# One hybrid backbone layer: eight low parts of weight chunks on GpSimd, token loads, token pairs and roots one step later

### What is the reference?

```python
# x (1, 512, 2048), ctx (1, 256, 2048), one layer, float32
sh, sc, gt = split(silu(c) @ w_ada + b_ada)          # the same for c_ctx
h_l = rmsnorm(x_l, norm_g) * (1.0 + sc) + sh         # tokens
h_c = rmsnorm(x_c, norm_g) * (1.0 + sc_c) + sh_c     # context
u_l = h_l @ w_in                                     # 2048 x 4928
u_c = h_c @ w_in[:, OFF_KV:OFF_MLA_G]
k_f = hyena_spectrum(L, ...)      # small MLP with two sines -> filter taps -> spectrum
# long convolution | latent attention | pooling, each gated by silu of a part of u_l
out_l = concatenate([hy, mla, pool])
x_l = x_l + gt * (out_l @ w_out)
return rmsnorm(x_l, final_norm_g)
```

### Which lines change?

GpSimd takes over `chunk_low` for the chunks 1 to 8, in its own order: 1 to 5 before the sum of squares of the first tap tile, 6, 7 and 8 before those of the next three. Five of the eight loads of x (512 KB each) are issued one step of stage A later or more, in the steps 6, 8, 9, 10 and 11 where it was 5, 7, 8, 9 and 10 (and the squares with them); the two halves of the root move from j = 10 and 11 to 11 and 12, `scale` starts at j = 12, `tokens` at j = 13, so that four token blocks are made inside the loop, and 4 and 5 behind it, together with scales 6 and 7, ahead of `normed`. The low part of the hidden layer of the filter moves from chunk 0 to chunk 2 on VectorE, the load of `last_raw` one slot later.

```diff
--- before.py
+++ after.py
@@ -45,6 +45,8 @@
 CH = 4
 KW = 3
+POOL_LOWS = ((1, 2, 3, 4, 5), (6,), (7,), (8,))
+
@@ -58,7 +60,7 @@
-X_STEPS = (0, 2, 4, 5, 7, 8, 9, 10)
+X_STEPS = (0, 2, 4, 6, 8, 9, 10, 11)
@@ -547,7 +549,7 @@
                 load_b(n)
                 slot = n - 2
-                if slot == 1:
+                if slot == 2:
                     eng.wait_ge(mlp_sin, 4)
                     eng.dma_start(last_raw[:], t["tables"][:, 2048:2304]).then_inc(tab_in, 16)
@@ -695,8 +697,16 @@
                 raw, hi = wa_raw(j), lane(wa_hi, s, AW, AW)
                 eng.tensor_tensor(lane(wa_lo, s, 4 * P, AW), raw[:, 0:4 * P], hi[:, 0:4 * P], ALU.subtract)
                 eng.tensor_tensor(hi[:, AW - DR:AW], raw[:, 4 * P:AW - DR], hi[:, 4 * P:AW - DR], ALU.subtract).then_inc(wa_lo_done, 1)
+            def chunk_low(n):
+                eng.wait_ge(wb_hi_done, n + 1)
+                eng.wait_ge(wb_lo_done, n)
+                eng.tensor_tensor(lane(wb_lo, n % KW), lane(wb_raw, n % KW), lane(wb_hi, n % 2), ALU.subtract).then_inc(wb_lo_done, 1)
+
             for o in range(2):
                 for l in range(4):
+                    if o == 0:
+                        for n in POOL_LOWS[l]:
+                            chunk_low(n)
                     eng.wait_ge(taps_sq, 4 * o + l + 1)
                     a, b = squares[:, 0:L], squares[:, L:2 * L]
                     if l == 0:
@@ -864,9 +874,9 @@
             def modulation(j):
                 eng.wait_ge(comb_mm, j + 1)
-                if j in (11, 12):
-
-                    eng.wait_ge(sum_mm, j - 10)
+                if j in (12, 13):
+
+                    eng.wait_ge(sum_mm, j - 11)
                 eng.activation(mod[:, 4 * j + 2:4 * j + 4], ps[7][:, 2:4], ACT.Identity, bias=scale_bias[:, j:j + 1],
                                scale=par[:, P_NG + j:P_NG + j + 1]).then_inc(mod_scale, 1)
                 if j >= EARLY:
@@ -920,15 +930,15 @@
                     context_square(j + 1)
                 if j + 2 == KT - 1:
                     context_square(KT - 1)
-                if j in (10, 11):
-                    token_root(j - 10)
+                if j in (11, 12):
+                    token_root(j - 11)
                 if j + 1 in X_STEPS:
                     p = X_STEPS.index(j + 1)
                     token_square(2 * p)
                     token_square(2 * p + 1)
-                if j >= 12:
-                    tokens(2 * j - 24)
-                    tokens(2 * j - 23)
+                if j >= 13:
+                    tokens(2 * j - 26)
+                    tokens(2 * j - 25)
                 if j + 2 < KT:
                     rows_of_w(j + 2)
@@ -1233,6 +1243,8 @@
                     eng.activation(y_block(tok, b), y_block(tok, b), ACT.Copy, scale=rs[:, 3 * tok + 2:3 * tok + 3]).then_inc(fin_act, 1)
             chunk_high(0)
+            tokens(4)
+            tokens(5)
             eng.wait_ge(sum_mm, 3)
             eng.activation(tmp[:, L:LK], ps[7][:, 0:256], ACT.Sqrt, bias=eps[:, 0:1], scale=1.0 / D).then_inc(root_done, 1)
             tokens(6)
@@ -1576,17 +1588,18 @@
                     p = X_STEPS.index(j + 1)
                     square_sum(2 * p)
                     square_sum(2 * p + 1)
-                if j in (10, 11):
-                    token_reciprocal(j - 10)
+                if j in (11, 12):
+                    token_reciprocal(j - 11)
+                if j >= 13:
+                    tokens(2 * j - 26)
+                    tokens(2 * j - 25)
                 if j >= 12:
-                    tokens(2 * j - 24)
-                    tokens(2 * j - 23)
-                if j >= 11:
-                    scale(2 * j - 22)
-                    scale(2 * j - 21)
+                    scale(2 * j - 24)
+                    scale(2 * j - 23)
             def chunk_low(n):
                 eng.wait_ge(wb_hi_done, n + 1)
+                eng.wait_ge(wb_lo_done, n)
                 eng.tensor_tensor(lane(wb_lo, n % KW), lane(wb_raw, n % KW), lane(wb_hi, n % 2), ALU.subtract).then_inc(wb_lo_done, 1)
             def gate_rows(k):
@@ -1975,6 +1988,10 @@
                     eng.tensor_scalar(end, end, r[:, 2:3], None, ALU.mult).then_inc(fin_done, 1)
             chunk_low(0)
+            tokens(4)
+            tokens(5)
+            scale(6)
+            scale(7)
             normed(0)
             normed(1)
             tokens(6)
@@ -1993,7 +2010,7 @@
                         folded(2 * o + (c - 4) // 4)
                     if c in (9, 11):
                         outputs(o, c - 9)
-                if n + 1 < 4 * B_GROUPS:
+                if POOL_LOWS[-1][-1] < n + 1 < 4 * B_GROUPS:
                     chunk_low(n + 1)
                 if n == 0:
                     tokens(8)
@@ -2020,7 +2037,7 @@
                     fixed_low(2)
                 if n == TF[1] - 1:
                     fixed_low(3)
-                if n == 0:
+                if n == 2:
                     eng.wait_ge(mlp_sin, 3)
                     eng.tensor_tensor(h2[64:128, :], sines[1], h2[0:64, :], ALU.subtract).then_inc(mlp_sin, 1)
                 if n == 3:
@@ -2344,13 +2361,13 @@
                         combine(1)
                         hidden(1)
                     if i == 0 and j + 1 < KT:
-                        if j in (11, 12):
-                            eng.wait_ge(root_done, j - 10)
+                        if j in (12, 13):
+                            eng.wait_ge(root_done, j - 11)
                         ada_vectors(j + 1)
                     if i == 1 and 0 < j < KT - 1:
                         combine(j + 1)
-                    if i == 1 and j in (10, 11):
-                        square_sums(j - 10)
+                    if i == 1 and j in (11, 12):
+                        square_sums(j - 11)
                     if j == KT - 1 and i < 2:
                         mm.then_inc(mmA_done, 1)
```

### What does the profiler show before the change?

One profiled execution on the slowest core, in us unless ns is written; L12 is line 12 of the kernel. 1 busy time (PEld: TensorE's weight loads), 2 busy tenths in 40 slices (PEclk: granted clock), 3 DMA queues, 4 the chain that ended last, 5 costly groups with the idle time before them and its releaser, 6 DMA issues.

```text
span 907.4 us, 12258 instructions
## 1 busy us (share of the span) xinstructions
PE 889.1 (98%) x4750; PEld 739.3 (81%) x4750; DVE 695.2 (77%) x860; ACT 427.4 (47%) x635; POOL 199.1 (22%) x167
## 2 busy tenths in 40 slices
PE   9999999999999999999999999999999999999996
PEld 6777777678888888888888888989898988888885
DVE  5555896789997789967786585678686787869796
ACT  4655565534434544333324342555464456635464
POOL 1222300310002200001001773100100201495651
PEclk9999999999999999999999999999999999999999
DMA  9999942335473354478776242775667534875854
GB/s 358 418 416 421 397 178 70 105 100 191 140 186 99 99 149 170 170 216 329 286 287 216 75 149 95 170 233 150 124 182 196 100 142 187 306 240 187 232 185 186
DMA packets 37173, 184.67 MB, mean 204 GB/s; under 512 B 4443, under 2 KB 5851, under 8 KB 27004
## 3 DMA queue, kind: packets, MB, share of 16 engines
q1 hardware_dynamic: 32816, 147.84, 44.1%
q0 software_dynamic: 3968, 35.65, 16.0%
q10 hardware_dynamic: 332, 0.40, 0.1%
HBM read 177.98 MB, written 37.75 MB: 238 GB/s over the span
## 4 chain that ended last, share of the span: by engine, by line
PE 85%; DVE 6%; DMA 4%; ACT 3%; issue 2%; SPq 0%; POOL 0%; DVEq 0%; ACTq 0%
PE pp L2367 38%; PE pp L2683 17%; PE pp L2397 17%; PE pp L2284 3%; DMA ada_raw<-in_w_ada_dram 3%; PE pp L2260 3%; PE pp L2649 2%; PE pp L2640 1%; PE pp L2641 1%; PE pp L2290 1%; DVE softmax_stats L1875 1%; DMA ada_raw<-in_w_scale_dram 0%; DVE pt_lo L1890 0%; ACT U L1162 0%; PE pp L2466 0%
## 5 line engine op out<-in xcount | busy, mean ns | idle before, releaser
L2367 PE MATMUL pp<-h_hi,w_hi 128*128 128x512 f32 x544 | 214.0, 393 | 2.4 <-ACT UG L1242 1.4
L2367 PE MATMUL pp<-h_hi,w_lo 128*128 128x512 f32 x544 | 212.5, 391 | 0.0
L2367 PE MATMUL pp<-h_lo,w_hi 128*128 128x512 f32 x544 | 212.3, 390 | 0.0
L1590 DVE TENSOR_TENSOR w_lo<-w_raw,w_hi 128x1024 fp32r<-128x1024 f32 x68 | 91.2, 1341 | 71.0 <-ACT w_hi L939 70.3
L939 ACT ACTIVATE w_hi<-w_raw 128x1024 fp32r<-128x1024 f32 x68 | 71.8, 1056 | 132.0 <-PE pp L2367 131.9
L2367 PEld LDWEIGHTS pp<-h_hi,w_hi 128*128 128x128 f32 x544 | 102.6, 189 | 24.3 <-issue 2.9
L2367 PEld LDWEIGHTS pp<-h_hi,w_lo 128*128 128x128 f32 x544 | 102.5, 188 | 21.7
L2367 PEld LDWEIGHTS pp<-h_lo,w_hi 128*128 128x128 f32 x544 | 102.6, 189 | 20.6
L2683 PE MATMUL pp<-wo_hi,side_hi 128*128 128x512 f32 x224 | 87.3, 390 | 0.1
L2683 PE MATMUL pp<-wo_hi,side_lo 128*128 128x512 f32 x224 | 87.2, 389 | 0.0
L2683 PE MATMUL pp<-wo_lo,side_hi 128*128 128x512 f32 x224 | 87.1, 389 | 0.0
(11 more groups left out here) (364 smaller groups left out, 1945.2 us busy)
## 6 DMA issues: line engine op xcount, KB each, us to landing
w_raw<-in_wb_dram SPq DMA_DIRECT2D x68, 512.0 KB, 3.8
ada_raw<-in_w_ada_dram SPq DMA_DIRECT2D x15, 2048.0 KB, 12.7
w_out_sums<-in_w_out_dram POOLq DMA_DIRECT2D x16, 1024.0 KB, 9.7
w_gate_raw<-in_w_gate_dram SPq DMA_DIRECT2D x16, 1024.0 KB, 7.2
wo_raw<-w_out_sums SPq DMA_DIRECT2D x16, 1024.0 KB, 4.9
wo_raw<-in_w_out_dram SPq DMA_DIRECT2D x12, 1024.0 KB, 4.9
wa_raw<-in_wa_dram SPq DMA_DIRECT2D x18, 288.0 KB, 7.7
UG<-in_xT_dram SPq DMA_DIRECT2D x7, 512.0 KB, 8.7
```

What stands on the lines that cost most here:

```text
L1590: eng.tensor_tensor(lane(wb_lo, n % KW), lane(wb_raw, n % KW), lane(wb_hi, n % 2), ALU.subtract).then_inc(wb_lo_done, 1)
L2367: mm = eng.matmul(ps[i][:], w, x, start=(kk == 0 and m == 0), stop=(kk == KT - 1 and m == 2))
```

### What were the times without the change?

| | |
|---|---|
| median of 3 runs | 909.27 us (907.92 to 909.46) |
| the profiled execution, its own time | 909.16 us |
| its span in the profile | 907.4 us |
| PE busy | 889.1 us, 98% |
| DVE / ACT / POOL busy | 695.2 / 427.4 / 199.1 us (77 / 47 / 22%) |
| chain that ended last | PE 85%, DVE 6%, DMA 4%, ACT 3%, issue 2% |
| DMA busy share, 20 to 120 us / 120 to 130 us | 0.99 to 1.03 / 0.20 |

### What was predicted before the run?

The prediction took TensorE to bound the kernel, so that only its idle time counts. Its terms, +2.7 - 1.0 - 1.0 + 0.6 = +1.3 us, gave about 910.6 us, between 907.9 and 913.2.

### Did it help?

The edit cost 0.74% of the run time.

| | before | after |
|---|---|---|
| median, lowest to highest | 908.79 us (907.92 to 909.46) | 915.39 us (914.21 to 916.71) |
| the profiled execution, its own time | 909.16 us | 915.78 us |
| its span | 907.4 us | 914.0 us |
| PE busy | 889.1 us | 891.8 us |
| POOL busy | 199.1 us | 220.9 us |

The ratio of after to before is 1.0074, with a 95% interval of 1.0060 to 1.0089: 6.6 us slower. Four executions stand behind each median.

What follows compares the result with a forecast made beforehand.

Steps and rivals of the forecast that it cites:

- within 0.2%: The outcome of a time within 0.2% of the kernel before; chance 0.5, against 0.15 for faster and 0.35 for slower.
- The bottleneck: Whole kernel: TensorE bounds it, busy for 889.1 of 907.4 us, so only its idle time counts.
- the place of the largest loss: The hand-over from stage A to stage B, where TensorE waits behind VectorE for chunk 0; 2.7 us added.
- One more pair of tokens and one more of scales ahead of `normed` add 2.7 us to the wait.: Hand-over to stage B: a further pair of `tokens` (1.33 us) and of `scale` (1.32 us) lengthen TensorE's wait of 1.4 us.
- The added wait costs its length, +2.7 us in the sum.: Ahead of chunk 0: the longer wait of TensorE enters the sum as +2.7 us.
- Blocks of w_ada come sooner, -1.0 us.: Stage A, blocks 9 to 11: later loads of x shorten TensorE's 2.0 us of waits; half of it counted, -1.0 us.
- The taps start earlier, -1.0 us.: Spectrum's 2.0 us wait for `tap_lo`: VectorE, free of the low parts, starts the taps earlier, -1.0 us.
- GpSimd's longer low parts cost 0.6 us, at chunks 6 to 8 alone.: Low parts take about 2.7 us on GpSimd against 1.34; chunks 1 to 5 have room, 6 to 8 not quite: +0.6 us.
- Nothing behind chunk 8 changes.: Behind chunk 8: no change, and a full TensorE gives nothing back later.

### Why was the prediction wrong?

The prediction was 910.6 us, between 907.9 and 913.2 us, with "within 0.2%" as the likeliest outcome; measured were 915.39 us, 0.74% slower. The bottleneck, the place of the largest loss and the added wait there were right. The sum was wrong because it counted only TensorE's waits: it had no term for the clock, and its term for GpSimd was too small.

**The main cause.** Between the end of stage A and chunk 0 VectorE makes one more pair of token blocks and one more pair of scales before it applies the factor to bank 0 (`normed`). TensorE waits 4.09 us there where it waited 1.41 us, its clock falls to 1.2 GHz in the wait, and the first half of chunk 0 runs at that clock. In the profiles this puts the 13th matmul of chunk 0 4.34 us later, two thirds of the 6.66 us that are lost by chunk 18. The second cause is GpSimd's low parts: with all of them back on VectorE nothing more is lost behind chunk 0 (4.27 us there, 4.26 at chunk 18), and the kernel took 912.68 us. With `normed` at its early place as well it took 908.50 us, as fast as the kernel before (909.32): together the two causes explain the whole loss. The times of the kernels don't say which is larger. Alone, the early `normed` saved 1.8 us and the low parts back on VectorE 2.7 us; each is worth more once the other is mended (4.2 and 5.1 us).

Point by point:

- *One more pair of tokens and one more of scales ahead of `normed` add 2.7 us to the wait.* Right, 2.68 us.
- *The added wait costs its length, +2.7 us in the sum.* This is the step that failed. The wait costs the clock as well: the first twelve matmuls of chunk 0 started every 0.43 us and not every 0.23 us, 2.4 us more, so that the term was 5.1 us and not 2.7. With 15 matmuls of no use in the wait, chunk 0 started at 124.53 us, no sooner, but at full clock, and the kernel took 910.96 us, 4.4 us less. The granted clock was 0.996 to 0.999 in its ten executions, against 0.989 to 0.993 in the four of the changed kernel and 0.995 to 0.998 in the kernel before beside them. The profile of before had shown a fall of the clock behind a short idle stretch (0.83 between 150 and 160 us), and the sum gave it no term. The Trainium skill, "TensorE: Matmul & The Clock Gate", section "What's actually happening", says that the array runs at 1.2 GHz when it has idled and at 2.4 GHz once it has been busy. These traces agree, with 0.50 behind the wait and 1.00 when the wait was filled; behind the wait of 1.4 us in the kernel before it stayed at 1.00.
- *Blocks of w_ada come sooner, -1.0 us.* Near in this profile: the waits for them fell from 2.0 to 0.9 us and stage A ended 0.74 us earlier. But it isn't clear of scatter: five kernels with the same later loads waited 0.8 to 1.6 us for these blocks, and with `normed` first and no low parts on GpSimd stage A ended 0.46 us later than before.
- *The taps start earlier, -1.0 us.* Overrated: the waits for `tap_lo` went from 2.0 to 1.4 us.
- *GpSimd's longer low parts cost 0.6 us, at chunks 6 to 8 alone.* Too small, and its path was too narrow. The direct waits for `w_lo` rose from 0.2 to 1.6 us. Unseen was what GpSimd's low parts do to VectorE: the low part of the hidden layer of the filter met one of them and took 2.77 us and not 0.69. The load of `last_raw` waits for it, ScalarE waits for the load and TensorE for ScalarE, so that the wait ahead of chunk 4 grew from 0.85 to 1.76 us and the slow clock behind it lasted longer, 0.9 us each. The Trainium skill, "SBUF — State Buffer", section "SBUF: two separate sides", calls the port pair that the two engines share an exclusive lock, for operations of VectorE with two SBUF inputs beside one of GpSimd that reads SBUF. The traces agree: the operation that met GpSimd's low part began 0.32 us after it and ended 0.55 us behind it.
- *Nothing behind chunk 8 changes.* Right: the delay of TensorE's first matmul against the kernel before is 6.65 us at chunk 9 and 6.66 us at chunk 18.

**Why the parts don't add up.** The four kernels with `normed` late or first, and with GpSimd's low parts or without, took (median, and in brackets the ratio to the kernel before beside them):

| | low parts on GpSimd | none on GpSimd |
|---|---|---|
| `normed` late | 915.39 us (1.0074) | 912.68 us (1.0040) |
| `normed` first | 913.55 us (1.0044) | 908.50 us (0.9979) |

The early `normed` is worth 4.2 us without GpSimd's low parts and 1.8 us with them; taking GpSimd's low parts away is worth 2.7 us behind a late hand-over and 5.1 us behind an early one. The ratios have the same order, but with four executions of three of the kernels and some 0.0015 to either side of each ratio the difference between the rows isn't clear of the noise. The profiles show how it comes about: a late start of chunk 0 hides that `w_lo` and `h_lo` of chunks 2 and 3 are late; with an early start TensorE waited 1.44 and 1.68 us for them. The later loads, roots and token pairs by themselves cost nothing: with both causes taken away the kernel took 908.50 us against 909.32 us before. Beside GpSimd's low parts something of them seems to cost: with these low parts alone put into the kernel before it took 911.10 us, with the later steps and the later load of `last_raw` as well (and `normed` first) 913.55 us.

**What stays open.** With the load of `last_raw` put back alone the kernel took 911.50 us, 3.9 us less, of which the wait that it removes explains 0.9. In its profile the clock was low for a shorter time behind the same wait (4.07 us), and didn't fall at all behind chunk 4; over its five executions the granted clock was 0.992 to 0.997, against 0.989 to 0.993. Whether the load brings that about, or the clock's fall only came at another moment, was not tried.

### What carries over to other kernels?

Where the busiest engine is TensorE, price an added wait twice: its length, and half speed for what follows, if the rows show the clock fall behind waits of that size. In a queue that hands over between stages put the operation that the next stage waits for first, and the work for later chunks behind it. Work moved to GpSimd is not simply taken off VectorE when both read their operands from SBUF: count most of GpSimd's duration as a possible hold-up of VectorE (here 2.1 us of 2.5 and of 2.8), and look for what waits behind the operation that it hits.

### What did the runs show of the hardware?

- Behind a wait of 4.1 us TensorE's clock was 1.2 GHz, in all three profiles that have it; in the changed kernel it fell before work resumed, with the load of `last_raw` put back only afterwards (0.83 from 124 to 126 us). The same wait cost 2.4 us of clock in the changed kernel, 1.6 us with that load put back and 2.7 us without GpSimd's low parts: by so much more than the first matmul of chunk 0 its 13th is late. Behind a wait of 1.4 us at the same place the clock stayed at 1.00, in all four profiles that have it.
- Behind the wait of 0.8 us ahead of chunk 4, which follows matmuls of a single column, the clock fell in some kernels (before: 0.62 and 0.52 in the two stretches from 150 to 154 us) and in others not (with the load of `last_raw` put back: 1.00 throughout).
- A subtraction of 128x1024 values took 1.22 us on VectorE just ahead of chunk 0 of the changed kernel (1.34 us on average in the kernel before) and 2.36 to 3.43 us on GpSimd. Two operations of VectorE that take 1.41 us together took 3.55 us when such a subtraction ran beside them.
